# Moving the first state update, the output projection's start and one tile split in a two-layer hybrid decoder step

## The diff under test

The first state update runs after the 12 transposes instead of ahead of them. The output projection no longer waits for the last merged block ahead of its first tile; it still waits for each block's split where it uses it. The first weight tile of the projection is split after merged block 4 instead of block 5, and the counting follows. The four products that spread the state factors over the partitions become one: VectorE first multiplies the factors with a 4 x 4 selection into `wsel`, and one matmul with ones spreads all four heads.

```diff
+        wsel = take(MH * NB).rearrange("p (h b) -> p h b", h=MH)
-        take(P - NS)
+        take(P - 2 * NS)
...
         def out_high_at(kind, i):       # out_low_at likewise
-            order = [("m", k) for k in range(6)] + [("w", 0), ("m", 6), ("m", 7)] + [("w", d) for d in range(1, 8)]
+            order = [("m", k) for k in range(5)] + [("w", 0), ("m", 5), ("m", 6), ("m", 7)] + [("w", d) for d in range(1, 8)]
...
 TensorE:
-                for h in range(MH):
-                    i = mm(ps[:, 6, 384 + h * NB:384 + h * NB + NB], headsel[0:MH, h, :], R[0:MH, T + TS - 1:N:TS])
-                i.then_inc(rt_pe.sem, 1)
+                mm(ps[:, 6, 384:416], ones[0:MH, :], wsel[0:MH, :, :].rearrange("p h b -> p (h b)")).then_inc(rt_pe.sem, 1)
...
                 pe.wait_ge(mh_ev.sem, mh_ev.at(l))
-                state_update(0)
                 pe.wait_ge(cp_ev.sem, cp_ev.at(l))
                 for h in range(MH):
                     pe.wait_ge(hn_ev.sem, hn_ev.at(l, h + 1))
...
                     i.then_inc(om_pe.sem, 1)
+                state_update(0)
...
-                pe.wait_ge(f_ev.sem, f_ev.at(l))
                 pe.wait_ge(cn_ev.sem, cn_ev.at(l))
...
 ScalarE:
-                for k in range(6):
+                for k in range(5):
                     merged_high(k)
                 out_high(0)
+                merged_high(5)
                 merged_high(6)
...
 VectorE:
+                dve.wait_ge(row_a.sem, row_a.at(l))
+                x = R[0:MH, T + TS - 1:N:TS]
+                tt(wsel[0:MH, :, :], headsel[0:MH, :, 0:NB], bass.AP(x.tensor, x.offset, [x.ap[0], [0, MH], x.ap[1]]), ALU.mult)
                 dve.wait_ge(gsS_in.sem, gsS_in.at(l))
...
-                    if d == 6:
+                    if d == 5:
                         out_low(0)
```

## What the kernel has to compute

```python
# end of mlstm_chunk (M_HEADS 4, M_HEAD_DIM 128): per sample a state of 128 x 128 per head
m_new = jnp.maximum(b_last + m0, jnp.max(log_s, axis=1))
ws = jnp.exp(log_s - m_new[:, None, :])
wc = jnp.exp(b_last + m0 - m_new)              # the state's factor, 8 samples x 4 heads
c_new = wc[..., None, None] * c0 + jnp.einsum('bsh,bshd,bshe->bhde', ws, k, v)
...
# end of mixer, D_MODEL 1024
merged = jax.nn.sigmoid(g_a) * (o_nsa @ prm['w_up_a']) + jax.nn.sigmoid(g_b) * (o_m @ prm['w_up_b'])
return merged @ prm['w_out'], ...
```

## Baseline

| what | value |
|---|---|
| time, median of 3 runs | 1543.61 us (1543.26 to 1545.34) |
| the profiled execution's own time | 1542.96 us |
| its span in the trace | 1541.4 us |
| busy: TensorE matmul / weight load | 1518.2 us (99%) / 957.5 us (62%) |
| busy: VectorE / ScalarE / GpSimd | 675.0 (44%) / 392.7 (25%) / 150.7 us (10%) |
| chain that ended last, by engine | TensorE 95%, VectorE 3%, DMA 1% |
| HBM traffic | 275 GB/s over the span |

### One profiled run, no edit

The page is one execution under the profiler, slowest core; times in us unless marked ns, Lnnn a source line. Parts: engine busy times, 40 slices in busy tenths (PEclk is TensorE's granted clock), DMA queues, the critical chain, the costliest instruction groups (busy, mean ns, idle before and its releaser), DMA issues.

```text
span 1541.4 us, 32768 instructions
## 1 busy us (share of the span) xinstructions
PE 1518.2 (99%) x13658; PEld 957.5 (62%) x13658; DVE 675.0 (44%) x1595; ACT 392.7 (25%) x824; POOL 150.7 (10%) x219
## 2 busy tenths in 40 slices
PE   9999999999999999999999999999999999999998
PEld 6877776899999988777676343433434343434333
DVE  4564525665565267452563431424232423314235
ACT  2344422344443134342223111011110111110112
POOL 3222022100000023302210100000000000000010
PEclk9999998999999999999999999999999999999999
DMA  9559260845555365525378899999999999999993
GB/s 336 166 169 286 68 180 28 246 126 166 165 161 185 106 232 184 165 83 140 80 230 353 311 396 425 408 423 405 424 409 422 411 413 412 419 426 405 425 421 145
DMA packets 145225, 422.16 MB, mean 274 GB/s; under 512 B 11481, under 2 KB 104921, under 8 KB 120449
## 3 DMA queue, kind: packets, MB, share of 16 engines
q1 hardware_dynamic: 132640, 381.43, 65.6%
q0 software_dynamic: 12064, 38.45, 7.5%
q10 hardware_dynamic: 384, 0.28, 0.1%
HBM read 402.05 MB, written 22.19 MB: 275 GB/s over the span
## 4 chain that ended last, share of the span: by engine, by line
PE 95%; DVE 3%; DMA 1%; ACT 0%; issue 0%; DVEq 0%; SPq 0%; ACTq 0%
PE ps L808 94%; PE ps L812 2%; DVE arena L1987 1%; DMA arena<-in_w_in 1%; DVE arena L1861 0%; DVE dense_low L1861 0%; ACT dense_high L1464 0%; DVE arena L2593 0%; DVE arena L1989 0%; DVE out_low L1861 0%; ACT arena L1461 0%; DVE arena L1984 0%; DVE arena L1985 0%; DVEq L1992 0%; ACT arena L1464 0%
## 5 line engine op out<-in xcount | busy, mean ns | idle before, releaser
L808 PE MATMUL ps<-arena 128*128 128x288 f32 (+17 forms) x2504 | 449.0, 359 | 12.0 <-DVE arena L2008 3.0
L808 PEld LDWEIGHTS ps<-arena 128*128 128x128 f32 (+7 forms) x2504 | 314.0, 167 | 134.9 <-issue 57.2
L808 PE MATMUL ps<-weights_in,item_rows 128*32 128x384 f32 (+1 forms) x4608 | 335.0, 450 | 0.0
L1861 DVE TENSOR_TENSOR arena<-arena,ps 96x384 f32<-96x384 f32 (+7 forms) x138 | 67.0, 519 | 462.0 <-ACT arena L1461 432.7
L808 PEld LDWEIGHTS ps<-weights_in,item_rows 128*32 128x32 f32 x4608 | 149.8, 110 | 187.4 <-issue 155.8
L1461 ACT ACTIVATE arena<-ps 32x384 f32<-32x384 f32 (+5 forms) x174 | 78.4, 451 | 637.7 <-PE ps L808 625.9
L808 PE MATMUL ps<-weights_in,gated 128*32 128x512 f32 x2040 | 224.4, 592 | 0.0
L808 PEld LDWEIGHTS ps<-weights_in,gated 128*32 128x32 f32 x2040 | 66.2, 110 | 144.3 <-issue 143.1
L2511 DVE STREAM_TRANSPOSE gated<-arena 32x192 f32<-32x192 f32 (+1 forms) x384 | 135.2, 352 | 7.7
L808 PE MATMUL ps<-weights_in,item_first 128*32 128x384 f32 x1536 | 126.8, 490 | 0.0
L1461 ACT ACTIVATE arena<-arena 128x128 f32<-128x128 f32 (+12 forms) x191 | 75.4, 409 | 134.2 <-DVE arena L1861 74.7
(11 more groups left out here) (213 smaller groups left out, 1500.8 us busy)
## 6 DMA issues: line engine op xcount, KB each, us to landing
weights_in<-in_moe_w SPq DMA_DIRECT2D x142, 1536.0 KB, 14.2
weights_in<-in_moe_w SPq DMA_DIRECT2D x48, 1024.0 KB, 14.5
ffn_in<-in_ffn_w SPq DMA_DIRECT2D x30, 1024.0 KB, 7.5
arena<-in_w_in SPq DMA_DIRECT2D x32, 384.0 KB, 4.1
dense_in<-in_w_in SPq DMA_DIRECT2D x8, 768.0 KB, 5.8
arena<-in_w_out SPq DMA_DIRECT2D x16, 384.0 KB, 3.8
token_slots<-arena SPq DMA_DIRECT2D x13, 384.0 KB, 7.5
dense_in<-in_w_in SPq DMA_DIRECT2D x8, 603.0 KB, 9.2
```

What stands on the lines that cost most here:

```text
L808: return nc.tensor.matmul(out, lhsT, rhs, start=start, stop=stop)
L1861: return V.tensor_tensor(out, x, y, op)
```

## On the chip

Change in run time: -0.88%.

With the change the kernel takes 1532.38 us (median of 8 runs, 1531.05 to 1536.67); the kernel before, run beside it, 1545.40 us (8 runs, 1541.49 to 1551.95). The ratio is 0.9912, 95% interval 0.9888 to 0.9936: 13.6 us less by the ratio (the medians differ by 13.0 us), where 9.6 us were forecast. On the 1543.61 us from which the forecast started, this ratio gives 1530.0 us, under the range of 1532.0 to 1542.0 us. The profiled execution took 1532.53 us, its span is 1530.9 us.

A forecast was written before the change was run, and what follows sets the result against it. TensorE was taken to bound the kernel where the change acts. Saving 1.75 us per layer, 3.5 us in all, gave 1540.1 us; 6.3 us of clock gave 1533.8 us. It predicted 1534.0 us, range 1532.0 to 1542.0.

The forecast's parts named there:

- The saved waits: Both waits in each layer's merge plus the head products, net of the stall: 1.75 us per layer, 3.5 us in all.
- The stall: At the projection's second block, the second weight tile is split only after the last block: about 0.9 us per layer.
- The wait behind the transposes: TensorE idles ahead of the memory branch's first upward block; the moved state update fills it: 0.66 us per layer.
- that ahead of the projection: TensorE's 1.54 us wait for the last merged block goes; after tile-split delay and stall, 0.6 us net per layer.
- Four small products made into one: Head products of about 0.2 us each, which ScalarE waits out, become one: 0.5 us per layer.
- the clock's whole price: Layer 0's 82 merge matmuls at granted clock 0.50 take 28.49 us against 22.15 us in layer 1: 6.3 us.
- The mechanism: Layer 0's clock fall begins at the gap the change fills, so filling it likely removes the fall: 6.3 us.
- the likeliest case: Layer 0's clock fall goes with the filled gap: 1533.8 us; faster by over 0.2% was given 0.75.

## Review

### Why the forecast had the direction right and the size wrong

**Main cause.** The kernel became 13.6 us faster (ratio 0.9912), and about three quarters of that is TensorE's clock, not work. Time multiplied by granted clock, the estimate of a run at full clock, went from 1531.4 us (mean of 66 runs before) to 1527.7 us (8 runs after): 3.7 us of saved waits and products. What the clock costs went from 16.0 to 5.4 us: 10.6 us. The two add up to 14.3 us, as the 66 runs have a mean of 1547.4 us and the eight beside the change, which give the ratio, 1546.5 us. The 5.4 us that remain are about what lies outside the merges: the profiled execution after reads 0.50 for some 12 us, around 15 us, around 834 us and from 1525.6 us on, and half of that is 6 us.

That falls around the 12 transposes of each merge are what the kernel before loses beyond this was shown without the change: with five matmuls per layer whose results nobody reads (unread matmuls, below) set between and behind the transposes it did 4.4 us more work, kept its clock at 1.00 through both merges of the profiled execution, lost 5.3 us to the clock and took 1540.99 us, 5.7 us less than before by its ratio of 0.9963. By which of its parts the change itself spares the clock is open.

**The saved waits: close in sum, each part too small.** The forecast said 3.5 us in all, 1.75 us per layer; time x clock gives 3.7 us, the two profiled executions 4.2 us (10.5 us less 6.3 us of clock), and the rows of layer 1, which ran at full clock in both profiles, 2.3 us for that layer. The stall was forecast too small as well, which hid part of the difference:
- The wait behind the transposes (0.66 us idle) and that ahead of the projection (1.54 us) are both gone; from the last wait ahead of the merge to the projection's start 58.42 us became 55.54 us, 2.88 us. The forecast counted 2.20 us of idle time. Its idle rows understate the wait: without it the next matmul starts before the last one's modelled end, here by 0.38 us at the projection (the stretch ends at 279.96 us, the projection starts at 279.58 us). The Trainium skill, "TensorE: Matmul & The Clock Gate", sections "Single matmul latency" and "Back-to-back issue gap", has it for bf16 matmuls that one matmul's latency is longer than the spacing of a stream. This trace agrees by those 0.38 us.
- Four small products made into one saved 0.65 us (17.63 to 16.98 us from the products to the next wait in layer 1), forecast 0.5 us; ScalarE's wait behind them went from 0.90 to 0.25 us.
- The forecast stall at the projection's second block is there, 0.82 us idle against 0.9 us. It gave back 1.22 us in layer 1: the lead over the kernel before fell from 11.85 to 10.63 us.

**The clock: the step that failed.** The forecast took 6.3 us as the clock's whole price, from the one profile before, in which layer 0 ran at 0.50 for 13.7 us and layer 1 did not. That price was right for that execution: the same 82 matmuls took 28.49 and 22.15 us, and the two profiled executions differ by 10.5 us, of which this is 6.3 us. The Trainium skill, "TensorE: Matmul & The Clock Gate", section "Terms", puts the penalty at half the throttled time for a halved clock. The estimate from the 13.7 us is 6.8 us; the rows show 6.34 us, and some 0.3 us of the difference is that 0.6 us of the low time fell into idle time. But one profile is one draw. Runs of the kernel before went from 1540.14 to 1553.39 us with clocks of 0.995 to 0.986, and a third of them lay above 1552 us, where the loss is some 22 us (0.014 of 1552 us). The three runs from which the forecast started, 1543.26 to 1545.34 us, held none of these. So the term for the clock measured 10.6 us in the mean, not 6.3 us.

**The mechanism was half right.** The forecast said that the 0.66 us gap behind the transposes starts the fall and that filling it ends the fall. The merges of the profiled kernel after did keep their clock, but that the likeliest case came is in part luck, as the gap does not start the long falls. In the profile before, the clock fell as the gap began: the transposes of layer 0 end at 258.41 us, and the mean of 0.73 from 258.30 to 258.60 us puts the fall at some 258.44 us, before TensorE had stood idle for 0.1 us.

```profile
256.17 2.24 PE L812 MATMUL ps<-arena 128*128 128x128 f32 x12
```

```profile
258.30:258.60 0.30, 0.11 (x1) 0.00 (x0) 0.28 (x2) 0.00 (x0) 0.00 (x0) 0.73 0.00 0
```

With the one product alone the clock fell 0.1 us or more before the transposes of layer 0 ended, and with the gap filled by unread matmuls 0.7 and 1.5 us before. Two falls of 3.4 us, both in layer 1, began inside the gap, some 0.3 us into it (the product alone; all but the update). With the update moved alone there was no gap, and the clock still fell behind the transposes and the update in both layers. What changed is how long it stayed low. Where the gap was left, three of five falls seen in merges lasted 13.7 us (the kernel before twice, the product alone once) and two 3.4 us; where it was filled or the update moved, none of six lasted 13.7 us: five took 3.4 us, one 6.8 us. In both orders one full-width upward block and then a state update with 32 of 128 rows come next; with the update moved that block follows at once, before it the gap came first. That this is why the falls are shorter is not shown.

**What stays open.** Lost to the clock were 14.0 us with the update moved alone, 10.5 us with the one product alone, 8.3 us with both, 9.2 us with the update moved and the projection's start and tile split changed, 11.4 us with all but the update, 5.4 us with everything. No single part does it; each removes low time or moves the moments at which TensorE comes to the places where its clock can fall, and the runs do not tell these two apart. Why the clock fell behind the moved update in the kernels with parts of the change, and in neither layer of the profiled execution of the whole, was not shown; with 8 runs, two of them at 1535.85 and 1536.67 us and a clock of 0.995, it may fall there too at times.

### What to carry to other kernels

Before pricing a low clock from one profile, list time and granted clock over many executions: time x clock separates what a change does to the work from what it does to the clock. Look at what TensorE does ahead of each fall; here it was a row of transposes, with or without a short wait behind them. Unread full-width matmuls between them can pay, as here 4.4 us of them bought 10.7 us. Price a removed wait in a pipelined stream at its idle time plus the overlap that comes back (here 2.88 us where 2.20 us were idle), and look at once for the next operand that is not ready.

### What the runs showed of the hardware that was not expected

The clock can fall with no idle time at all: in the kernel with the update moved alone TensorE was busy for all of 17.00 us in layer 0's merge, and the clock went to 0.50 behind 2.19 us of transposes and a state update of 32 rows. The Trainium skill, "TensorE: Matmul & The Clock Gate", section "Part 4: PE-mode transpose", says that transposes do not count as busy for the clock gate as matmuls do. The transposes with unread matmuls between them, at 1.00 throughout both merges, agree with it, as does a fall that the change does not touch, in the kernel with the update moved alone 94 us into the span, behind 13 transposes and an idle 1.52 us:

```profile
90.24 1.77 PE L812 MATMUL ps<-arena 128*36 128x128 f32 x13
93.53 4.75 PE L808 MATMUL ps<-arena 128*128 128x305 f32 x11 [1.52 <-DVE arena L2008]
```

```profile
93.70:97.00 3.30, 3.30 (x7) 2.22 (x7) 1.81 (x9) 3.25 (x7) 1.63 (x4) 0.50 0.64 216
```

The profiled kernel after has the same 13 transposes and a wait of 1.51 us there and keeps its clock, so the clock falls behind the same sequence in one execution and not in another. Likewise the kernel before kept its clock in layer 1, behind the same 12 transposes and 0.66 us of idle time, in both its profiles.
